# Streaming encoder step on one core: an end by chunks of 352 tokens, a new order of the first loads, and VectorE making the low part of each next stage's second weight block

## What was changed

- **First loads.** SP issues MR's first half, block 0, MR's second half, block 1, block 2, COL, block 3, then waits for COL and issues IDENT. WX moves from the arena to the place of HH and HL, so it needs no wait for MR. ACT and DVE take memory halves and blocks in turn (half 0, block 0, half 1, block 1). PE waits for COL and IDENT only after the memory products; ahead of them it runs 14 matmuls of ONES with ONES, 128 columns in fp32, into bank 7, whose results nobody reads.
- **Joints.** DVE makes the low part of the next stage's second block (WL[:, 1]) at the end of `last_adds`; POOL no longer does and waits for it before its next block.
- **End.** `final_down` takes the place of `last_down` in f1: 24 tiles j = 8 c + o (chunk c, row tile o) of 6 matmuls in banks j % 6. Tile j waits for the add of tile j - 6. DVE adds 352 columns at a time, and from tile 16 on multiplies chunk 0 in between. ACT squares by tile into SQ, C2 and RSTD2; POOL adds five of them per chunk (squares 0 to 5), and PE's total of a chunk is three matmuls, of POOL's sum and of squares 6 and 7, placed behind tile 11, tile 18 and the last one. ACT makes logarithm and exponential of a chunk together, behind squares (1, 3), (2, 2) and the last. The outputs go out in six stores of half a chunk (four row tiles x 352 columns).

```diff
@@ -149,7 +149,7 @@
-        WX = place("WX", [P, 2, BLK], offset=arena)
+        WX = place("WX", [P, 2, BLK], offset=hh_off)
         WHX = put("WHX", [P, 2, BLK], F32R)
@@ -249,6 +249,10 @@
+        def last_square(c, o):
+            return chunk(SQ[:, o // NCH, :], o % NCH) if o < 6 else chunk((C2, RSTD2)[c % 2], o - 6)
         def tiled(x):
@@ -276,6 +280,8 @@
             n_act[q] = Steps(sem(f"norm_{q}_act"), [s + str(m) for m in range(KT) for s in ({"inp": ["sq", "hi"], "fin": ["sq"]}.get(q, ["sq", "hi"]))])
+            if q == "fin":
+                n_act[q] = Steps(n_act[q].sem, [f"sq{j}" for j in range(NCH * KT)])
             n_sum[q] = sem(f"norm_{q}_sum")
@@ -344,7 +350,7 @@
         outs = sem("outputs")
-        fin = sem("fin_y")
+        fin, last_tile = sem("fin_y"), sem("last_tiles")
         mark = {"R": 60, "H": 62, "S": 66, "inp": KT - 1}
@@ -368,7 +374,7 @@
             do(dv.memset(ONES[:], 1.0))
-            for h in range(2):
+            def memory_low(h):
                 k = slice(4 * h, 4 * h + 4)
@@ -390,7 +396,8 @@
                 return done
-            for _ in range(2):
+            for h in range(2):
+                memory_low(h)
                 kv_low(low[0])
@@ -460,6 +467,10 @@
                         norm_lo(nxt, m - 1)
+                if nxt != "fin":
+                    dv.wait_ge(w_hi, N0[nxt] + 2)
+                    dv.tensor_tensor(WL[:, 1, :], WR[:, 1, :], WH[:, 1, :].bitcast(F32), ALU.subtract).then_inc(w_lo, 1)
@@ -907,7 +918,30 @@
                     group(g, g * 12 + (t0 - 8), False)
-                last_adds(q, t0 + 125, nxt)
+                if nxt != "fin":
+                    last_adds(q, t0 + 125, nxt)
+            def final():
+                def scale(c, o):
+                    if o == 0:
+                        dv.wait_ge(n_rs["fin"], 2 * c + 2)
+                    x = chunk(X[:, o, :], c)
+                    dv.scalar_tensor_tensor(out=x, in0=x, scalar=col("g_fin", o), in1=chunk(RSTD, c), op0=ALU.mult, op1=ALU.mult).then_inc(fin, 1)
+                for j in range(NCH * KT):
+                    c, o = divmod(j, KT)
+                    dv.wait_ge(last_tile, j + 1)
+                    if c == 0:
+                        dv.wait_ge(add["f1"], 72 + o + 1)
+                    x = chunk(X[:, o, :], c)
+                    dv.tensor_tensor(x, x, PS[:, j % 6, 0:CW], ALU.add).then_inc(add["f1"], 1)
+                    if j >= 16:
+                        scale(0, j - 16)
+                dv.wait_ge(add["f1"], 80 + NCH * KT)
+                for c in (1, 2):
+                    for o in range(KT):
+                        scale(c, o)
@@ -968,11 +1002,7 @@
-            dv.wait_ge(n_rs["fin"], 6)
-            dv.wait_ge(add["f1"], 88)
-            for m in range(KT):
-                dv.scalar_tensor_tensor(out=X[:, m, :], in0=X[:, m, :], scalar=col("g_fin", m), in1=RSTD[:],
-                                        op0=ALU.mult, op1=ALU.mult).then_inc(fin, 1)
+            final()
@@ -1023,7 +1053,11 @@
-            pe.wait_ge(ld, 32)
+            pe.wait_ge(ready, 2)
+            for _ in range(14):
+                pe.matmul(PS[:, 7, 0:P], ONES[:], ONES[:], start=True, stop=True)
             def impulses():
@@ -1073,6 +1107,7 @@
+            pe.wait_ge(ld, 32)
             pe.wait_ge(kv_copy, 16)
@@ -1428,7 +1463,57 @@
                     a_tile(nb + 5, 1, 1, v.at("hid0", g))
-                last_down(n + 64, v.at("lo0", 10), v.at("hid1", 10), fa[l].at("hi1", 10), v.at("lo1", 10), lambda j: (add[q], 79 + j))
+                if l == 0:
+                    last_down(n + 64, v.at("lo0", 10), v.at("hid1", 10), fa[l].at("hi1", 10), v.at("lo1", 10), lambda j: (add[q], 79 + j))
+                else:
+                    final_down(n + 64, v.at("lo0", 10), v.at("hid1", 10), fa[l].at("hi1", 10), v.at("lo1", 10))
+            def final_down(nb, free0, free1, hi, lo):
+                def weights(k, o):
+                    w = slice(k * 512 + o % 4 * P, k * 512 + (o % 4 + 1) * P)
+                    return WH[:, o // 4, w], WL[:, o // 4, w]
+                def total(c):
+                    bank = PS[:, 6 + c % 2, 0:CW]
+                    pe.wait_ge(n_sum["fin"], 5 * (c + 1))
+                    if c == 2:
+                        pe.wait_ge(n_rs["fin"], 1)
+                    pe.matmul(bank, ONES[:], chunk(RSTD, c), start=True, stop=False)
+                    for o in (6, 7):
+                        pe.wait_ge(*n_act["fin"].at(f"sq{KT * c + o}"))
+                        mm = pe.matmul(bank, ONES[:], last_square(c, o), start=False, stop=o == 7)
+                    mm.then_inc(n_tot["fin"], 1)
+                h0, l0 = chunk(HH[:, 0, :], 0), chunk(HL[:, 0, :], 0)
+                h1, l1 = chunk(HH[:, 1, :], 0), chunk(HL[:, 1, :], 0)
+                pe.wait_ge(w_lo, nb + 1)
+                pe.wait_ge(*free0)
+                for o in range(4):
+                    if o == 3:
+                        pe.wait_ge(*free1)
+                    mms(PS[:, o, 0:CW], *weights(0, o), h0, l0, True, False)
+                pe.wait_ge(*hi)
+                for o in range(4):
+                    for w in weights(1, o):
+                        pe.matmul(PS[:, o, 0:CW], w, h1, start=False, stop=False)
+                pe.wait_ge(w_lo, nb + 2)
+                for o in (4, 5):
+                    mms(PS[:, o, 0:CW], *weights(0, o), h0, l0, True, False)
+                    for w in weights(1, o):
+                        pe.matmul(PS[:, o, 0:CW], w, h1, start=False, stop=False)
+                pe.wait_ge(*lo)
+                for o in range(6):
+                    pe.matmul(PS[:, o, 0:CW], weights(1, o)[0], l1, start=False, stop=True).then_inc(last_tile, 1)
+                for j in range(6, NCH * KT):
+                    c, o = divmod(j, KT)
+                    pe.wait_ge(add["f1"], 80 + j - 5)
+                    for k in range(2):
+                        mm = mms(PS[:, j % 6, 0:CW], *weights(k, o), chunk(HH[:, k, :], c), chunk(HL[:, k, :], c), k == 0, k == 1)
+                    mm.then_inc(last_tile, 1)
+                    if j in (11, 18):
+                        total(c - 1)
+                total(2)
@@ -1481,24 +1566,21 @@
             ffn(1)
-            norm_total("fin", range(NCH))
...
         def _(sp):
-            for h in range(2):
-                sp.dma_start(MR[:, 4 * h:4 * h + 4, :], a["memT"][:, 4 * h:4 * h + 4, :]).then_inc(mem_ld[h], 16)
             def block_at(n):
...
             for s in range(4):
+                if s < 2:
+                    sp.dma_start(MR[:, 4 * s:4 * s + 4, :], a["memT"][:, 4 * s:4 * s + 4, :]).then_inc(mem_ld[s], 16)
+                sp.dma_start(kv_slot(s)[0], a["w"][s]).then_inc(kv_raw[s], 16)
                 if s == 2:
                     sp.dma_start(COL[:], a["cols"]).then_inc(ld, 16)
-                    sp.wait_ge(ld, 16)
-                    sp.dma_start(IDENT[:], a["ident"]).then_inc(ld, 16)
-                    sp.wait_ge(mem_lo, 2)
-                sp.dma_start(kv_slot(s)[0], a["w"][s]).then_inc(kv_raw[s], 16)
+            sp.wait_ge(ld, 16)
+            sp.dma_start(IDENT[:], a["ident"]).then_inc(ld, 16)
@@ -1563,10 +1645,11 @@
             stream(N0["outb"] + 4, STREAM)
-            for m in range(KT):
-                sp.wait_ge(fin, m + 1)
-                sp.dma_start(a["y"][:, m, :], X[:, m, :]).then_inc(outs, 16)
-            sp.wait_ge(outs, 16 * KT)
+            for c, o0, o1 in [(c, o, o + 4) for c in range(NCH) for o in (0, 4)]:
+                sp.wait_ge(fin, KT * c + o1)
+                w = slice(c * CW, (c + 1) * CW)
+                sp.dma_start(a["y"][:, o0:o1, w], X[:, o0:o1, w]).then_inc(outs, 16)
+            sp.wait_ge(outs, 16 * 2 * NCH)
@@ -1652,17 +1735,29 @@
+            def last_sums():
+                for c in range(NCH):
+                    for o in range(1, 6):
+                        pool.wait_ge(*n_act["fin"].at(f"sq{KT * c + o}"))
+                        if o > 1:
+                            pool.wait_ge(n_sum["fin"], 5 * c + o - 1)
+                        pool.tensor_tensor(chunk(RSTD, c), last_square(c, 0) if o == 1 else chunk(RSTD, c), last_square(c, o), ALU.add).then_inc(n_sum["fin"], 1)
             for ph, nxt in (("out", "x0"), ("x0", "f0"), ("f0", "c1"), ("c1", "x1"), ("x1", "f1"), ("f1", "fin")):
...
                     blocks(start)
+                if nxt == "fin":
+                    last_sums()
+                    continue
                 for b in range(2):
...
                         sum_squares(nxt, 4 * b + m)
-                    if nxt != "fin":
-                        lo_block(start + b, b)
+                    if b == 0:
+                        lo_block(start, 0)
+                pool.wait_ge(w_lo, start + 2)
                 done[0] = start + 2
@@ -1701,7 +1796,7 @@
-            for h in range(2):
+            def memory_part(h):
                 act.wait_ge(mem_ld[h], 16)
@@ -1735,6 +1830,8 @@
```

(25 more changed lines are left out.)

## The program it belongs to

```python
for layer in range(2):
    h = rms_norm(x, norm_mix[layer])
    if layer == 0:
        proj = h @ w_in_even
        x = x + concat([s5_mixer(u), swa_attention(q, k, v)]) @ w_out_even
    else:
        gate_b, gate_c, z = split(h @ w_in_odd, 3)
        x = x + (gate_b * causal_conv(gate_c * z)) @ w_out_odd
    h = rms_norm(x, norm_xattn[layer])
    x = x + cross_attention(h, mem_k[layer], mem_v[layer], wq, wo)
    h = rms_norm(x, norm_ffn[layer])
    up = h @ w_up
    x = x + (silu(causal_conv(up[..., :2816])) * up[..., 2816:]) @ w_down
y = rms_norm(x, norm_final)
```

## Baseline

| | us |
|---|---|
| median of three runs | 2943.57 (2942.31 to 2948.49) |
| the profiled execution | 2943.91 |
| its span, first to last instruction | 2942.1 |
| PE busy in it | 2859.0 |
| DVE, ACT, POOL busy | 1562.9, 771.9, 765.7 |
| DMA, mean | 64 GB/s |

### One profiled run, no edit

One profiled execution on the slowest core, in us unless ns is written; L12 is line 12 of the kernel. 1 busy time (PEld: TensorE's weight loads), 2 busy tenths in 40 slices (PEclk: granted clock), 3 DMA queues, 4 the chain that ended last, 5 costly groups with the idle time before them and its releaser, 6 DMA issues.

```text
span 2942.1 us, 44372 instructions
## 1 busy us (share of the span) xinstructions
PE 2859.0 (97%) x18009; PEld 2787.4 (95%) x18009; DVE 1562.9 (53%) x1868; ACT 771.9 (26%) x1261; POOL 765.7 (26%) x350
## 2 busy tenths in 40 slices
PE   8999999999999999999999999999999999999996
PEld 8986799998999999999999999999899999999996
DVE  8867455555555444544463343555564555455444
ACT  5217644233311111111141111432341111111112
POOL 0106325222421211212251211521252211212213
PEclk9989999999999999999999999999999999999998
DMA  8274331110111111111111111121011111111111
GB/s 314 108 158 149 135 99 59 57 43 29 44 50 43 43 50 43 44 49 43 50 42 45 44 50 43 58 65 44 29 44 43 43 50 43 45 48 43 50 43 67
DMA packets 69132, 187.33 MB, mean 64 GB/s; under 512 B 7328, under 2 KB 25120, under 8 KB 67760
## 3 DMA queue, kind: packets, MB, share of 16 engines
q1 hardware_dynamic: 48928, 156.84, 15.8%
q10 hardware_dynamic: 20112, 29.19, 3.5%
HBM read 167.44 MB, written 21.59 MB: 64 GB/s over the span
## 4 chain that ended last, share of the span: by engine, by line
PE 84%; DVE 6%; POOL 4%; issue 3%; ACT 2%; DMA 1%; DVEq 0%; POOLq 0%; ACTq 0%; SPq 0%
PE PS L982 26%; PE PS L984 26%; PE PS L983 26%; POOL RSTD L1585 3%; PE PS L1126 2%; DVE G L859 1%; DVE X L889 1%; PE PS L1183 1%; PE PS L1146 0%; PE PS L1174 0%; PE PS L1326 0%; POOL WL L1576 0%; DVE HL L756 0%; DVE XQL L744 0%; DVE XQL L750 0%
## 5 line engine op out<-in xcount | busy, mean ns | idle before, releaser
L982 PE MATMUL PS<-XH,WH 128*128 128x352 f32 x3456 | 1119.8, 324 | 9.9 <-POOL WL L1576 4.3
L984 PE MATMUL PS<-XH,WL 128*128 128x352 f32 x3456 | 1112.0, 322 | 0.0
L983 PE MATMUL PS<-XL,WH 128*128 128x352 f32 x3456 | 1109.6, 321 | 0.0
L1576 POOL TENSOR_TENSOR WL<-WR,WH 128x1024 fp32r<-128x1024 f32 x216 | 527.0, 2441 | 1969.0 <-ACT WH L1673 1969.0
L982 PEld LDWEIGHTS PS<-XH,WH 128*128 128x128 f32 x3456 | 649.1, 188 | 16.7 <-POOL WL L1576 7.1
L983 PEld LDWEIGHTS PS<-XL,WH 128*128 128x128 f32 x3456 | 650.5, 188 | 0.8
L984 PEld LDWEIGHTS PS<-XH,WL 128*128 128x128 f32 x3456 | 651.1, 188 | 0.0
L1673 ACT ACTIVATE WH<-WR 128x1024 fp32r<-128x1024 f32 x216 | 228.6, 1060 | 1359.8 <-PE PS L984 1332.4
L982 PE MATMUL PS<-HH,WH 128*128 128x352 f32 x1662 | 540.3, 325 | 6.6 <-DVE X L806 3.3
L984 PE MATMUL PS<-HH,WL 128*128 128x352 f32 x1662 | 534.4, 322 | 0.0
L983 PE MATMUL PS<-HL,WH 128*128 128x352 f32 x1662 | 533.4, 321 | 0.0
(11 more groups left out here) (327 smaller groups left out, 2780.7 us busy)
## 6 DMA issues: line engine op xcount, KB each, us to landing
WR<-in_w SPq DMA_DIRECT2D x224, 512.0 KB, 3.2
WK<-in_w SPq DMA_DIRECT2D x16, 512.0 KB, 4.8
XR<-in_x ACTq DMA_DIRECT2D x8, 528.0 KB, 7.3
X<-in_x SPq DMA_DIRECT2D x8, 528.0 KB, 7.5
out_y<-X SPq DMA_DIRECT2D x8, 528.0 KB, 3.0
WX<-in_w SPq DMA_DIRECT2D x8, 512.0 KB, 5.7
CM<-scratch_cm SPq DMA_DIRECT2D x2, 2048.0 KB, 10.3
scratch_uj<-UJ ACTq DMA_DIRECT2D x1, 2128.0 KB, 7.0
```

Of the source, the lines that this page charges most:

```text
L982: pe.matmul(out, h, rh, start=start, stop=False)
L983: pe.matmul(out, h, rl, start=False, stop=False)
L984: return pe.matmul(out, l, rh, start=False, stop=stop)
L1576: pool.tensor_tensor(WL[:, s, :], WR[:, s, :], WH[:, s, :].bitcast(F32), ALU.subtract).then_inc(w_lo, 1)
```

## Forecast, written ahead of the run

TensorE (PE), busy 97% of the span, was taken as the bound, so only its standstills counted: start 3.3, joints 4.6, end 5.5, together 13.4 us, from 2943.91 to 2930.5 us; range 2924.5 to 2938.

## Timing with the edit

New time over old: 0.9961, so close to no change.

| | median, us | runs | ratio to the kernel before, 95% interval |
|---|---|---|---|
| before | 2942.14 | 6 | |
| changed | 2932.89 (2926.8 to 2936.78) | 6 | 0.9961 [0.9950, 0.9972] |
| changed, a second series | 2929.43 (2928.47 to 2934.41) | 6 | 0.9952 [0.9933, 0.9970] |

By the first ratio the change gives 11.5 us (0.0039 x 2942), with an interval of 8.2 to 14.7; the second series gives 14.1 us. Forecast were 13.4 us. The medians alone differ by 9.3 us in the first series and by 16.5 us in the second (2945.90 before, 2929.43 changed), so the gain is known to a few us only. The profiled execution took 2935.43 us with a span of 2933.6.

The account below looks back on a forecast made before the run.

Parts of the forecast that it names:

- it can win back the waits between them, 2.8 us until 22 and some more behind ACT until 38: Start: DVE recovers waits between its small operations if the loads allow; supports the 3.3 us taken, bounds 1 and 4.5.
- rival 2: Start gives only about 0.5 us, since reloads come no earlier or the clock falls after warm-up; 2933.3 us, chance 0.15.
- 0 to 1.7 us: Start: gain from the warm-up raising PE's clock before real work, depending on whether the clock survives PE's following pause.
- PE's side: Start: PE's own gain, 2.3 us from starting earlier plus 1.7 from the clock, 4.0 us.
- the totals' 1.25 us: Joints: time PE takes to total two chunks, four records by their pitch, before it needs the second block's low part.
- cover of 0.1 us: Joints: DVE's block ends at 2162.65, PE needs it at 2162.8, so the wait of 0.86 us vanishes whole.
- Rival 1: Joints: DVE's new block gets its turn ahead of POOL's last sum; -1 instead of 4.6 us, 2936 us, chance 0.10.
- the third root: End: last chunk's table load, logarithm, table load and exponential take 3.65 us behind the last total, until 2928.0 or 2929.8.
- the worse of the two cases: End: last total runs at half clock until 2926.1, span ends at 2937.5, gain 4.6 us instead of 6.4.
- Rival 3: Better than forecast: clock stays up at the end, POOL isn't held up, start gives 4.3 us; 2927 us, chance 0.15.
- Rival 4: End: POOL's 15 short sums cost as much as whole rows held up by DVE, 3.3 us; 2957 us, chance 0.03.
- Rival 5: Start: PE still waits near 11 us because w0's low part comes late; 2933 us, chance 0.03.

Follow-up runs that it names:

- the repeat: The kernel before, unchanged, run and profiled once more against the kernel before; ratio 0.9997 [0.9987, 1.0007].
- again: The changed kernel, unedited, run once more in a second series against the kernel before; median 2929.43 us, ratio 0.9952 [0.9933, 0.9970].
- start alone: The kernel before with only the change's start (load order, place of WX, warm-up, later IDENT wait); ratio to the kernel before 0.9997, 0.9 us gained.
- PE takes squares: The changed kernel, but in the last chunk POOL adds three squares only and PE's total takes the other five; ratio to the kernel before 0.9956.
- DVE waits: The changed kernel, but at the joints DVE waits for POOL's last sum ahead of its block; ratio to the kernel before 0.9959.

## Looking back

### Why the prediction was right or wrong

The forecast of 2930.5 us and the measured 2932.9 (2929.4 in the second series) agree well, but that is in part luck: the start's term was too large by 1.3 us or more, those of the joints and of the end too small by about 1 us each, and the errors nearly cancel.

**Start: forecast 3.3, measured 1 to 2.** Right: PE starts at 8.49 (8.7), the high part of w2 at 10.23 (10.5), DVE's small operations at 11.19 (11.0), the fifth block's reload at 11.45 (near 11). The step that failed is "it can win back the waits between them, 2.8 us until 22 and some more behind ACT until 38". DVE's first XL came at 35.59 (before 37.96, in the repeat 37.01), 1.4 to 2.4 us earlier, and its first u tile at 77.0 and in the changed kernel's repeat 77.3, against 79.4 and 78.8: 1.5 to 2.4 us, on either side of the 2 us that rival 2 was given. That low parts follow each other by DVE's own program every 2.4 us was not looked at: only the wait of 1.98 us ahead of 14.20 could be won back, and 1.76 of it were. Nor was ACT's copy, queued behind a high part, though the late reload was named. The warm-up's "0 to 1.7 us" was 0; in the sum it had counted within 4.0 us as PE's side. Averaged over the profiles, five of the changed start without other edits to it (changed, again, start alone, PE takes squares, DVE waits) have the first total at 69.3, four of the old start at 70.7: 1.4 us. The timed 0.9 us says the same. Rival 2 (0.5 us, chance 0.15) was closer on this term than the forecast.

**Joints: forecast 4.6, measured 5.7 to 5.9.** The mechanism was right: DVE's block gets its turn behind POOL's last sum, which keeps its 3.3 us, and the wait for POOL's block vanishes at all five joints. Its size was not. The mis-sized term is the totals' 1.25 us. PE can go on 1.03 us behind their first record, so before it had stood 1.23 us longer than that and not 0.86: the wait in the earlier trace rows begins at a modelled end. For the same reason the "cover of 0.1 us" was none; PE waits 0.20 us for DVE's block. Rival 1 didn't occur.

**End: forecast 5.5, measured 6.4 to 7.1 by (c), 8.0 timed.** From HL's end, 1.49 us earlier than before, the points came where the sum had them: POOL's first sum at 2897.06 (2898.5 - 1.5), first root at 2907.79 (2909.2 - 1.5), last down matmul at 2917.50, the drained tile forecast for 2919.1 - 1.5. Mis-sized were: POOL's sums, 1.05 to 1.08 apart instead of 0.88 where alone (a straight line between the two sizes that the prediction names gives 0.94, and single records have 0.93 to 0.95), so that PE waited 0.33 ahead of the first total, but only 1.13 instead of 1.3 beside DVE; and the third root, "3.65 us", of which ACT did the first table load at 2919.13 while PE was still waiting, so 2.36 were left (2923.40 to 2925.76). Multiplications took 0.50 each instead of 0.45, the store 3.8 instead of 4.1. The totals ran at half pace, as the worse of the two cases had it, and the end was still 2.4 us better than that case's 4.6. A table load takes 1283 ns by the Trainium skill, ScalarE: Activation LUTs, section "What ACT_TABLE_LOAD costs", and about 1380 ns of drain come on top. The trace agrees with the first (1.28 us); of the drain nothing shows here, since load, logarithm, load and exponential of the first root take 3.67 us end to end.

**Other rivals.** Rival 3 didn't come: the last totals ran at half pace and the start gave less, not more. Rival 4 is far off: fifteen short sums cost 0.93 to 1.13 us each. Rival 5 is refuted by the start at 8.49 us.

### What to carry to other kernels

When PE's first matmul moves forward, follow the next three or four instructions of every engine's queue by hand: here the gain ended at DVE, whose program has a fixed pace, and the clock warmed up for PE bought nothing, since PE then waited for ACT. A wait shown behind pipelined matmuls can be too short (0.86 us shown here, 1.23 by the starts); take the distance between starts at a place where nothing waits. And where one execution's pace wanders by a few us, cut the profile at events that both kernels share and compare the pieces.

### What the hardware showed that was not expected

- PE's pace in a stage without waits differs between executions of the same program, at full granted clock and without a change inside the stage: 1243, 1252 or 1261 matmuls of 352 columns in 200 us of the stage c1 (0.161, 0.160, 0.159 us each). Over a whole kernel 1% of pace is 29 us, so this alone could make the spread of some 10 us that runs of one kernel show.
- The granted clock behind the same 2.2 us wait at the start was 1.00 in some profiles, 0.84 and 0.73 in two others; the last total ran at either pace behind the same 2.34 us.
